# Which engine's queue carries the modulation weights: from GpSimd's own queue into SyncE's ordered list of loads

## The chip, the cores and the metric

The kernel runs on one core of a Trainium2 chip. The metric is the device time of one execution in microseconds (us); lower is better.

## The reference, cut to what matters

A sequence of 256 tokens with 1024 features passes through two networks of twelve stages in all: eight gated feed-forward stages and four mixers (two with attention and convolutions, a hybrid of sparse attention, a sliding-window attention). In the first six stages the norm ahead of a stage is shifted and scaled, and the result is gated, by vectors worked out from a condition `c`:

```
cond = silu(c)
for l in range(DEPTH):
    m = (cond @ w_mod[l] + b_mod[l]).reshape(bsz, 3, 3, D_MODEL)
    x = x + 0.5 * m[:, 0, 2] * swiglu(adaln_in(x, norm_g[l, 0], m, 0), w1, w3, w2)
    h = adaln_in(x, norm_g[l, 1], m, 1) @ w_in[l]
    ...
```

`w_mod` is 2 x 1024 x 9216 numbers: 18 vectors of 1024 values, each a product of `cond` with a 1024 x 1024 matrix. All is in float32. The feed-forward widths are 2752 and 2816, cut into 22 triples of 128 columns.

## The kernel before

**Weights.** The stage weights form one `stream` of 211 triples t, each of three blocks of 128 x 1024 floats (512 KB). In a feed-forward stage blocks 0 and 1 of a triple are 128 columns of w1 and w3, and block 2 is 128 rows of w2. Blocks 0 and 1 land together, as a "pair" (1 MB), in one of 3 slots of `land_p`; block 2, the "down" block (512 KB), lands in one of 3 slots of `land_d`. ScalarE (ACT) makes the rounded part `hi_p` or `hi_d` of a landed block (L1448), VectorE (DVE) makes the rest, `low_p` or `low_d` (L1963), and TensorE (PE) multiplies with both parts (L628, L629). ACT and DVE split the blocks in one fixed order, SPLITS.

**A step of a feed-forward stage.** In step j, DVE splits the down block of step j-1, multiplies gate by value (L2093), splits block 0 of the triple two ahead (j+2), makes `a_lo` (L2098), splits block 1 of triple j+2, and then works on the modulation blocks of this step. ACT goes through silu(j), block 0 of j+2, `a_hi`, block 1 of j+2, and the down block of j. Stage 2 has further DVE work in some steps, for the filter of a later mixer.

**Modulation blocks.** A block (g, k) holds 128 rows (k of 8) of vector g (of 18), 512 KB. `mod_block` has DVE multiply the landed block with the condition and sum it up along the row (L1796), one instruction per block, and count it in `mod_used`. Vectors 0 and 1 come at the start. MOD_AT says in which step of which feed-forward stage the others are worked on: stage 0 has 36 blocks in steps 3 to 20, two a step; stage 2 has 32 and stage 3 has 40, in steps 3 to 19; stage 5 has the 8 of vector 17. Twelve more, (6, 4) to (7, 7), are worked on inside mixer 1 (`mods_ab`), in four groups: (6, 4) to (6, 7), then (7, 0) to (7, 3), then, at the mixer's end, (7, 4) to (7, 7). The landed blocks live in 4 slots of `modw` (MODR), which are used in turn; those twelve live in 2 slots in the room of `biasT`.

**Who loads.** SyncE's queue (SP) issues vectors 0 and 1 and then the pairs and downs, in an order that `load_groups` works out beforehand by the time at which each one's slot should be free. Ahead of each, SP waits until the slot is free: for a pair until PE has finished the first products of the triple three before (`gu_ready`), for a down until a triple is used up (`triple_used`). GpSimd's queue (POOL) issues the blocks of vectors 2 to 17, by `load_mods`, each as soon as DVE has used the block that lay in its slot before:

```
pool.wait_ge(mod_used, n - held + 1)
if (g, k) in MOD_FIRST:
    pool.wait_ge(triple_used, FIRST[MOD_FIRST[g, k]])
pool.dma_start(mod_slot(g, k), wmod[g, k]).then_inc(mod_late[k % MODR], 16)
```

POOL does these in one order with its other work: vectors 2 and 3; then, once `rest_in` tells that the rest of the parameters has landed, six small steps on a table; vectors 4 to 6; once `rows_ready` tells that ACT has the bias rows, their way out to memory and back as the first set of `biasT` (L598, L607); vectors 7 to 16; two more sets of biases; vector 17; the last set. Both queues feed the same 16 DMA engines.

Of the kernel before, what the change touches and what calls it, by code (L numbers as in the profile page):

```python
# [17 lines left out]
KD = D // P  # L18
# [11 lines left out]
NPAIR = 3  # L30
NDOWN = 3
MODR = 4
# [36 lines left out]
FIRST = []  # L69
# [4 lines left out]
NT = _n  # L74
# [44 lines left out]
DOWN_NO = {t: n for n, t in enumerate(sorted(t for t, b in SPLITS if b == 2))}  # L119
DOWN_TRIPLES = sorted(DOWN_NO)  # L120
# [9 lines left out]
MOD_AT = {0: [[]] * 3 + spread(2, 7, 18, 4) + [[]], 2: [[]] * 3 + spread(8, 12, 17) + [[]] * 2,  # L130
          3: [[]] * 3 + spread(12, 17, 17) + [[]] * 2, 5: [[]] * 3 + spread(17, 18, 18) + [[]]}
RAW = (2, 3, 5)
MOD_FIRST = {min(some[0] for some in MOD_AT[i] if some): i for i in (2, 5)}
SHIFT0 = {1: [(1, k) for k in range(4)], 2: [(1, k) for k in range(4, KD)]}
_ab = iter([(6, k) for k in range(4, KD)] + [(7, k) for k in range(KD)])
MOD_AB = {(back, b): [next(_ab) for _ in range(count)] for back, b, count in AB_MODS}


def load_groups():

    pair_end, down_end = {}, {}
    for i, (kind, blocks) in enumerate(STAGES):
        f = FIRST[i]
        for n in range(-(-blocks // 3)):
            pair_end[f + n] = 3 * (f + n) + (2 if kind == "ffn" else 3.2)
            down_end[f + n] = min(3 * (f + n) + 9.0, 3 * (f + NFF) + 0.02 * n) if kind == "ffn" else 3 * (f + n) + 3.2
    freed = [(pair_end[t - NPAIR], "pair", t) for t in range(NPAIR, NT)]
    freed += [(down_end[DOWN_TRIPLES[n - NDOWN]] if n >= NDOWN else 0, "down", t) for t, n in DOWN_NO.items() if n]
    freed.sort(key=lambda load: load[0])
    groups = {(i, n): [] for i, (_, blocks) in enumerate(STAGES) for n in range(-(-blocks // 3))}  # L150
    for at, what, which in freed:
        t = int(at // 3)
        i = max(i for i in range(len(STAGES)) if FIRST[i] <= t)
        groups[i, t - FIRST[i]].append((what, which))
    return groups
# [36 lines left out]
def build(nc, stream, wmod, par, cst, cst0, xT, crow, out):  # L192
    scratch = nc.dram_tensor("bias_rows", (4, 16, 512), F32)
    with ExitStack() as ctx:
# [3 lines left out]
        def sem(name):  # L198
            return ctx.enter_context(nc.semaphore(name))
# [183 lines left out]
        hi_ready, lo_ready = sem("hi_ready"), sem("lo_ready")  # L383
        triple_used = sem("triple_used")
        mod_load = [sem(f"mod_load{i}") for i in range(2 * MODR)]
        mod_late = [sem(f"mod_late{i}") for i in range(MODR)]
        mod_used = sem("mod_used")
        cond_in = sem("cond_in")
        taps_out = sem("taps_out")
# [104 lines left out]
        @block.sync  # L494
        def _(sp):
            sp.dma_start(condb[:], bass.AP(crow.tensor, 0, [[0, P], [1, D]])).then_inc(cond_in, 16)
            def load_mod(g, k):

                if g:
                    sp.wait_ge(mod_used, k + 1)  # L500
                sp.dma_start(mod_slot(g, k), wmod[g, k]).then_inc(mod_load[k], 16)

            def load_pair(t):

                if t >= NPAIR:
                    old = max(i for i in range(NSTAGE) if FIRST[i] <= t - NPAIR)
                    if t - NPAIR < UNSHIFTED:
                        sp.wait_ge(bias0_mm, 1 if t == NPAIR else 2)
                    elif kinds[old] == "ffn":
                        sp.wait_ge(gu_ready, ffn_no[old] * NFF + t - NPAIR - FIRST[old] + 1)  # L510
                    else:
                        sp.wait_ge(triple_used, t - NPAIR + 1)
                w = D if half(t) else 2 * D
                sp.dma_start(land_p[:, t % NPAIR].rearrange("p b n -> p (b n)")[:, 0:w], stream[t, :, 0:w]).then_inc(land_load[t % NPAIR], 16)

            def load_down(t):

                n = DOWN_NO[t]
                if n >= NDOWN:
                    sp.wait_ge(triple_used, DOWN_TRIPLES[n - NDOWN] + 1)  # L520
                sp.dma_start(land_d[:, n % NDOWN], stream[t, :, 2 * D:3 * D]).then_inc(down_load[n % NDOWN], 16)

            load_pair(0)
            for k in range(2):
                load_mod(0, k)
            sp.dma_start(x[:], xT).then_inc(x_in, 16)
            sp.dma_start(par_s[:, 0:PAR_FIRST], par[:, 0:PAR_FIRST]).then_inc(par_in, 16)
            for k in range(2, KD):
                load_mod(0, k)
            load_pair(1)  # L530
            for k in range(4):
                load_mod(1, k)
            load_pair(2)
            load_down(0)
            for k in range(4, KD):
                load_mod(1, k)
            for i, (kind, blocks) in enumerate(STAGES):
                for n, t in enumerate(range(FIRST[i], AFTER[i])):
                    for what, which in LOADS[i, n]:
                        if what == "pair":  # L540
                            load_pair(which)
                        else:
                            load_down(which)
                    if i == 0 and n == 10:
                        sp.dma_start(par_s[:, PAR_FIRST:PAR_W], par[:, PAR_FIRST:PAR_W]).then_inc(rest_in, 16)
                        sp.dma_start(oh_s[0:99, :], cst0[0:99, 0:HOT // 2]).then_inc(cst0_in, 16)
                    if i == 0 and n == 15:
                        sp.dma_start(cst_s[:], cst).then_inc(cst_in, 16)
                    if i == 2 and n == 0:
                        sp.wait_ge(ssq_ready, 3)  # L550
                        sp.dma_start(late_s, cst0[:, HOT:CST0_W]).then_inc(decay_in, 16)
            for k, n in ((0, 2), (2, 2), (4, 2), (6, 1), (7, 1)):
                sp.wait_ge(affine_ready, KD * 6 + k + n)
                sp.dma_start(out[:, k:k + n, :], h[:, k:k + n, :]).then_inc(out_saved, 16)
            sp.wait_ge(out_saved, 80)
# [3 lines left out]
        def _(pool):  # L559
# [7 lines left out]
                ins.then_inc(tab_step, 1)  # L567
                pool.wait_ge(tab_step, n)

            def load_mods(first, last):  # L570

                for n in range(first, last):
                    g, k = n // KD, n % KD
                    held = 2 * MODR if n < 2 * KD + MODR else 2 if 6 * KD + 4 <= n < 8 * KD else MODR
                    pool.wait_ge(mod_used, n - held + 1)
                    if (g, k) in MOD_FIRST:
                        pool.wait_ge(triple_used, FIRST[MOD_FIRST[g, k]])
                    pool.dma_start(mod_slot(g, k), wmod[g, k]).then_inc(mod_late[k % MODR], 16)  # L578

            o1, o2 = PAR_AT["ng1"][0], PAR_AT["ng2"][0]  # L580
            pool.wait_ge(par_in, 16)
            g.tensor_scalar(par_s[:, o1:o1 + 48], par_s[:, o1:o1 + 48], TWICE, None, ALU.mult).then_inc(gains_set, 1)
            load_mods(2 * KD, 4 * KD)
            pool.wait_ge(rest_in, 16)
            g.tensor_scalar(ng63[:], par_s[:, o2:o2 + 48], ONCE, None, ALU.mult).then_inc(gains_set, 1)
            pool.wait_ge(gains_set, 2)
# [5 lines left out]
            table_step(4, g.tensor_copy(tab_b[64:96], tab_r[64:96]))  # L592
            table_step(5, g.tensor_tensor(tab_r[64:96], tab_r[64:96], tab_b[64:96], ALU.subtract))
            table_step(6, g.tensor_copy(tab_b[64:96], tab_r[64:96]))
            load_mods(4 * KD, 7 * KD)
            pool.wait_ge(rows_ready, 4)
            for which, n in enumerate((8, 8, 8, 16)):
                pool.dma_start(scratch[which, 0:n, :], f_rows[0:n, which, :]).then_inc(rows_saved, 16)  # L598
# [2 lines left out]
            for sets, before in (([(0, 0, 8)], None), ([(1, 0, 8), (2, 8, 8)], "cd"), ([(3, 0, 16)], "hy")):  # L601
                if before == "cd":
                    pool.wait_ge(conv_done, 8)
                elif before == "hy":
                    pool.wait_ge(pair_b, pair_no[STAGE_OF["hy"]] + 8)
                for which, at, count in sets:
                    pool.dma_start(biasT[:, at:at + count, :],  # L607
                                   bass.AP(scratch, which * 16 * 512, [[1, P], [512, count], [1, 384]])
                                   ).then_inc(bias_in, 16)
                if before is None:  # L610
                    load_mods(7 * KD, 17 * KD)
                elif before == "cd":
                    load_mods(17 * KD, 18 * KD)
            pool.wait_ge(bias_in, 64)


# [1120 lines left out]
        def _(dve):  # L1737
# [50 lines left out]
            def mod_block(g, k):  # L1788

                if g < 2:  # L1790
                    dve.wait_ge(mod_load[k], 16 * (g + 1))
                else:
                    dve.wait_ge(mod_late[k % MODR], (g - 2) * (16 * KD // MODR) + 16 * (k // MODR + 1))
                if k == 0 and g >= 2:
                    dve.wait_ge(mod_done, g - 1)
                v.scalar_tensor_tensor(mod_slot(g, k), mod_slot(g, k), 1.0, condb[:], ALU.mult, ALU.mult,  # L1796
                                       accum_out=macc[:, g % 2, k:k + 1]).then_inc(mod_used, 1)
                if k == KD - 1:
                    o = PAR_AT["bmod"][0]
                    dve.wait_ge(mod_used, g * KD + KD)  # L1800
                    v.tensor_tensor(modT[:, g, :], macc[:, g % 2, :], par_s[:, o + g * KD:o + (g + 1) * KD],
                                    ALU.add).then_inc(mod_done, 1)
# [919 lines left out]
```

## Time and profile before

| | |
|---|---|
| median of 3 runs | 1684.23 us (1684.08 to 1686.86) |
| the profiled execution | 1684.23 us |
| its span, first to last instruction | 1682.4 us |
| busy: PE, DVE, ACT, POOL | 88%, 82%, 59%, 5% of the span |
| DMA | 420.30 MB, 250 GB/s on average |

The median of the runs equals the profiled execution's own time, which is 1.8 us more than its span. A busy share is an average over stages with different limits. In the rows below, "SPq" and "POOLq" are sequencers that issue transfers; a bracket at the end of a row tells how long the engine had been idle before it, and what ended the idleness. A window's row has its borders and length in us, each engine's busy us, the granted TensorE clock as a share of full speed, the DMA engines' busy share and GB/s.

### The profile page before, as it was taken

To read this page: it belongs to the slowest core of one execution; us is meant where nothing else is said; L and a number is where in the kernel's file an instruction comes from. 1 tells how busy PE (TensorE), PEld (TensorE's weight loads), DVE (VectorE), ACT (ScalarE), POOL (GpSimd) and SP (SyncE) were. 2 spreads that over 40 slices of the span, in tenths; PEclk is the share of its full clock that TensorE was granted. 3 is DMA by queue.
4 is the path that set the end of the run, shared out by engine and by line. 5 is a ranking of instruction groups with operands and counts; after the bars stand their busy time and mean duration, and the time that the engine had idled before them with its cause. 6 is when DMAs were issued, how large, how long until landed. Compare 5 with 4: busy or idle time off the path is not lost.

```text
span 1682.4 us, 27728 instructions
## 1 busy us (share of the span) xinstructions
PE 1473.0 (88%) x11160; PEld 1404.2 (83%) x11160; DVE 1383.8 (82%) x2275; ACT 985.2 (59%) x1643; POOL 80.3 (5%) x152
## 2 busy tenths in 40 slices
PE   5896787778977988887899999899899999987997
PEld 4896776778977887766899999888899899867997
DVE  7597957789998998986788988796788888786986
ACT  4454545565566445653666766556666766676665
POOL 0012110001110110000000000000000000000000
PEclk8798988889998998999899999898899999999999
DMA  9499945559985996427697777434678677534773
GB/s 384 164 402 351 383 165 188 212 194 380 352 303 209 404 393 257 146 80 268 210 321 266 240 279 270 150 139 151 236 267 276 240 270 269 207 114 169 279 276 128
DMA packets 84972, 420.30 MB, mean 250 GB/s; under 512 B 9363, under 2 KB 9795, under 8 KB 58094
## 3 DMA queue, kind: packets, MB, share of 16 engines
q1 hardware_dynamic: 64478, 343.48, 56.0%
q0 software_dynamic: 20368, 75.06, 11.8%
q8 instruction: 89, 1.46, 0.3%
q14 instruction: 37, 0.30, 0.1%
HBM read 417.37 MB, written 1.13 MB: 249 GB/s over the span
## 4 chain that ended last, share of the span: by engine, by line
PE 51%; DVE 33%; DMA 8%; ACT 5%; issue 3%; POOL 1%; SPq 0%; DVEq 0%; POOLq 0%
PE pw L628 15%; PE pw L629 15%; DVE low_p L1963 10%; PE acc L628 8%; PE acc L629 8%; DVE modw L1796 5%; DVE low_d L1963 4%; DMA land_p<-stream 3%; DMA modw<-wmod 2%; DMA biasT<-wmod 2%; ACT hi_p L1448 1%; DVE proj L1943 1%; DVE gu L2093 1%; DVE a_lo L2098 1%; DVE x L2020 1%
## 5 line engine op out<-in xcount | busy, mean ns | idle before, releaser
L628 PE MATMUL pw<-h_hi,hi_p 128*128 128x256 f32 x2928 | 740.8, 291 | 54.6 <-DVE low_p L1963 37.4
L629 PE MATMUL pw<-h_lo,low_p 128*128 128x256 f32 x2928 | 731.1, 288 | 0.0
L628 PEld LDWEIGHTS pw<-h_hi,hi_p 128*128 128x128 f32 x2928 | 578.4, 198 | 71.1 <-issue 44.2
L629 PEld LDWEIGHTS pw<-h_lo,low_p 128*128 128x128 f32 x2928 | 578.3, 198 | 0.5 <-issue 0.2
L1963 DVE SCALAR_TENSOR_TENSOR low_p<-hi_p,land_p 128x1024 fp32r<-128x1024 f32 x418 | 507.5, 1221 | 71.4 <-ACT hi_p L1448 71.0
L1448 ACT ACTIVATE hi_p<-land_p 128x1024 fp32r<-128x1024 f32 x418 | 434.4, 1048 | 118.4 <-DMA land_p<-stream 118.2
L628 PE MATMUL acc<-a_hi,hi_d 128*128 128x256 f32 x1376 | 360.1, 296 | 59.0 <-DVE low_d L1963 58.6
L629 PE MATMUL acc<-a_lo,low_d 128*128 128x256 f32 x1376 | 355.8, 293 | 0.0
L628 PEld LDWEIGHTS acc<-a_hi,hi_d 128*128 128x128 f32 x1376 | 278.5, 202 | 66.5 <-issue 66.3
L629 PEld LDWEIGHTS acc<-a_lo,low_d 128*128 128x128 f32 x1376 | 279.1, 203 | 0.0
L1963 DVE SCALAR_TENSOR_TENSOR low_d<-hi_d,land_d 128x1024 fp32r<-128x1024 f32 x205 | 249.7, 1218 | 4.9 <-ACT hi_d L1448 4.8
L1448 ACT ACTIVATE hi_d<-land_d 128x1024 fp32r<-128x1024 f32 x209 | 218.2, 1045 | 2.9 <-DMA land_d<-stream 2.6
L1473 ACT ACTIVATE a_hi<-gu 128x256 fp32r<-128x256 f32 (+1 forms) x176 | 73.5, 418 | 170.3 <-DVE gu L2093 150.2
L1796 DVE SCALAR_TENSOR_TENSOR modw<-modw,condb 128x1024 f32<-128x1024 f32 x124 | 147.6, 1220 | 14.7 <-DMA modw<-wmod 14.6
L1466 ACT ACTIVATE gu<-gu 128x256 f32<-128x256 f32 x88 | 36.8, 418 | 149.0 <-DVE gu L2083 149.0
L2083 DVE TENSOR_TENSOR gu<-pw,rs 128x512 f32<-128x512 f32 x88 | 60.7, 690 | 62.3 <-PE pw L629 61.6
L578 POOL DMA_DIRECT2D modw<-wmod x116 | 61.7, 532 | 527.6 <-DVE modw L1796 509.6
L2098 DVE SCALAR_TENSOR_TENSOR a_lo<-gu,a_hi 128x256 fp32r<-128x256 f32 x163 | 68.4, 420 | 2.9 <-ACT a_hi L1473 2.9
L1469 ACT ACTIVATE gu<-pw 128x256 f32<-128x256 f32 (+1 forms) x79 | 29.4, 372 | 49.6 <-PE pw L629 49.6
L628 PE MATMUL pw<-h_hi,hi_d 128*128 128x256 f32 x120 | 33.3, 310 | 10.9 <-ACT proj L1548 9.1
L1796 DVE SCALAR_TENSOR_TENSOR biasT<-biasT,condb 128x1024 f32<-128x1024 f32 x20 | 24.1, 1225 | 22.4 <-DMA biasT<-wmod 22.1
L2093 DVE TENSOR_TENSOR gu<-gu 128x256 f32<-128x256 f32 x88 | 37.0, 420 | 4.5 <-ACT gu L1466 4.5
(356 smaller groups left out, 1767.9 us busy)
## 6 DMA issues: line engine op xcount, KB each, us to landing
land_p<-stream SPq DMA_DIRECT2D x207, 1024.0 KB, 5.2
land_d<-stream SPq DMA_DIRECT2D x209, 512.0 KB, 5.7
modw<-wmod POOLq DMA_DIRECT2D x116, 512.0 KB, 8.2
biasT<-wmod POOLq DMA_DIRECT2D x12, 512.0 KB, 4.7
biasT<-bias_rows POOLq DMA_DIRECT2D x3, 1536.0 KB, 9.2
modw<-wmod SPq DMA_DIRECT2D x8, 512.0 KB, 11.2
biasT<-wmod SPq DMA_DIRECT2D x8, 512.0 KB, 14.6
biasT<-bias_rows POOLq DMA_DIRECT2D x1, 3072.0 KB, 13.2
```

The source lines that it names most:

```text
L578: pool.dma_start(mod_slot(g, k), wmod[g, k]).then_inc(mod_late[k % MODR], 16)
L628: mm(o, lhs[0], rhs[0], start=start, stop=False, skip_group_check=True)
L629: return mm(o, lhs[1], rhs[1], start=False, stop=stop, skip_group_check=True)
L1448: fn(hi_block(t, b), land_block(t, b), ACT.Copy, scale=1.0 / TWICE).then_inc(hi_ready, 1)
L1466: fn(sig[:, j % 2, :], sig[:, j % 2, :], ACT.Silu).then_inc(silu_done, 1)
L1469: fn(sig[0:r, j % 2, :], pw[j % (LAG + 1)][0:r, 0:S], ACT.Silu).then_inc(silu_done, 1)
L1473: fn(a_hi[0:r, j % (LAG + 1), :], act_in[0:r, j % 2, :], ACT.Copy, scale=ONCE).then_inc(a_hi_ready, 1)
L1796: v.scalar_tensor_tensor(mod_slot(g, k), mod_slot(g, k), 1.0, condb[:], ALU.mult, ALU.mult, accum_out=macc[:, g % 2, k:k + 1]).then_inc(mo ...
L1963: v.scalar_tensor_tensor(fine[rows], hi[rows], -ONCE, land_block(t, b)[rows], ALU.mult, ALU.add).then_inc(lo_ready, 1)
L2083: v.tensor_tensor(gu[:, j % 2], pw[j % (LAG + 1)][:].rearrange("p (b s) -> p b s", b=2), rs[:].unsqueeze(1).to_broadcast([P, 2, S]), ALU.m ...
L2093: v.tensor_tensor(act_in[0:r, j % 2, :], sig[0:r, j % 2, :], up_half, ALU.mult).then_inc(gated_ready, 1)
L2098: v.scalar_tensor_tensor(low_act, act_in[0:r, j % 2, :], TWICE, a_hi[0:r, j % (LAG + 1), :], ALU.mult, ALU.subtract).then_inc(act_ready, 1)
```

## The change

SP issues all modulation blocks, as items of its ordered list; `load_mods` and the semaphores `mod_late` are gone, and POOL keeps the small table steps and the bias rows. The rule for when a slot is free is the same (the block 8, 4 or 2 before must have been used), and so are slots, sizes, the count of transfers and all work of the other engines. In the list a modulation block stands by an expected time: 0.1 after its slot is freed, but no earlier than three steps before its own step, and behind pairs and downs of the same time. An expected time counts blocks, three to a triple.

```
-MOD_FIRST = {min(some[0] for some in MOD_AT[i] if some): i for i in (2, 5)}
...
+    for (back, b), some in MOD_AB.items():
+        for g, k in some:
+            taken[g, k] = 3 * FIRST[1] + {2: 4.5, 3: 6.0, 8: 21.0}[back]
+    freed = [(pair_end[t - NPAIR], 0, "pair", t) for t in range(NPAIR, NT)]
+    freed += [(down_end[...] if n >= NDOWN else 0, 0, "down", t) for t, n in DOWN_NO.items() if n]
+    for i in MOD_AT:
+        for j, some in enumerate(MOD_AT[i]):
+            for g, k in some:
+                taken[g, k] = 3 * (FIRST[i] + j) + 2.6
+    for i in MOD_AT:
+        if i == 2:
+            for g, k in ((g, k) for some in MOD_AB.values() for g, k in some):
+                freed.append((max(3 * FIRST[1] + 0.1, taken[g - (k < 2), (k - 2) % KD] + 0.1), 1, "mod", (g, k)))
+        for j, some in enumerate(MOD_AT[i]):
+            for g, k in some:
+                early = 3 * (FIRST[i] + max(j - 3, 0)) + 2.7
+                freed.append((max(early, taken.get((g - (k < MODR), (k - MODR) % KD), 0) + 0.1), 1, "mod", (g, k)))
+    freed.sort(key=lambda load: load[0:2])
...
             def load_mod(g, k):
-                if g:
-                    sp.wait_ge(mod_used, k + 1)
-                sp.dma_start(mod_slot(g, k), wmod[g, k]).then_inc(mod_load[k], 16)
+                held = 2 * MODR if g * KD + k < 2 * KD + MODR else 2 if (6, 4) <= (g, k) < (8, 0) else MODR
+                if g * KD + k >= held:
+                    sp.wait_ge(mod_used, g * KD + k - held + 1)
+                for i in (2, 5):
+                    if (g, k) == min(some[0] for some in MOD_AT[i] if some):
+                        sp.wait_ge(triple_used, FIRST[i])
+                sp.dma_start(mod_slot(g, k), wmod[g, k]).then_inc(mod_load[k if g < 2 else k % MODR], 16)
...
                     for what, which in LOADS[i, n]:
-                        if what == "pair":
+                        if what == "mod":
+                            load_mod(*which)
+                        elif what == "pair":
...
-            def load_mods(first, last):
-                for n in range(first, last):
-                    ...
-            load_mods(2 * KD, 4 * KD)
-            load_mods(4 * KD, 7 * KD)
-                if before is None:
-                    load_mods(7 * KD, 17 * KD)
-                elif before == "cd":
-                    load_mods(17 * KD, 18 * KD)
```

Worked out, the new list reads, around step j = 5 of stage 2 (triple 36): ... down 36, pair 39, **(8, 7), (9, 0)**, down 37, pair 40, **(9, 1), (9, 2)**, down 38, pair 41, ... The bold blocks wait for DVE to have used those of the step just ended. In mixer 1 it reads: **(6, 4), (6, 5)**, down 23, down 24, pair 25, down 25, **(6, 6) to (7, 5)**, pair 26, down 26, pair 27, ...

## Rows read from the trace of the kernel before

**Rows 1.** Windows: the modulation steps of feed-forward 0, 2 and 3
```profile
core 0: us, PE busy (x) PEld busy (x) DVE busy (x) ACT busy (x) POOL busy (x), PEclk, DMA share, GB/s
81.90:202.80 120.90, 100.03 (x796) 97.57 (x794) 109.32 (x158) 60.51 (x84) 22.10 (x40) 0.96 0.99 387
...
372.30:485.60 113.30, 104.51 (x784) 97.69 (x784) 112.53 (x165) 59.94 (x86) 16.41 (x31) 0.95 0.95 365
...
537.20:651.30 114.10, 101.12 (x787) 98.98 (x785) 110.00 (x159) 57.32 (x80) 18.51 (x35) 0.96 1.00 396
```

**Rows 2.** Waits over the span: us in total, times, longest us
```profile
DVE biasT L1796 <- DMA biasT<-wmod: 22.1, 8, 10.3
...
DVE modw L1796 <- DMA modw<-wmod: 14.6, 9, 8.7
```

**Rows 3.** DVE's timeline, steps 4 to 6 of feed-forward 2
```profile
378.63 0.08 DVE L1796 DVE_READ_ACCUMULATOR modw<-modw,condb 128x1 f32 x1
378.63 1.22 DVE L1963 SCALAR_TENSOR_TENSOR low_d<-hi_d,land_d 128x1024 fp32r<-128x1024 f32 x1
...
385.05 1.22 DVE L1963 SCALAR_TENSOR_TENSOR low_d<-hi_d,land_d 128x1024 fp32r<-128x1024 f32 x1
...
386.52 1.22 DVE L1963 SCALAR_TENSOR_TENSOR low_p<-hi_p,land_p 128x1024 fp32r<-128x1024 f32 x1
```

**Rows 4.** POOL's timeline, same stretch
```profile
377.86 0.53 POOL L578 DMA_DIRECT2D modw<-wmod  x1 [4.75 <-DVE modw L1796]
```

**Rows 5.** SP's timeline, steps 3 and 4 of feed-forward 2: start us, us, engine
```profile
372.45 0.33 SPq L521 DMA_DIRECT2D land_d<-stream  x1
376.29 0.33 SPq L514 DMA_DIRECT2D land_p<-stream  x1
```

**Rows 6.** The tile modw: durations ns min/median/max of issuing; then issue to landing
```profile
L578 POOL DMA_DIRECT2D modw<-wmod x116: 528/528/752, 32.7 to 869.1; - x116
...
DMA to landing us min/median/max: 3.6/8.3/15.5
```

**Rows 7.** The tile land_d, issue to landing
```profile
DMA to landing us min/median/max: 3.5/5.7/20.1
```

**Rows 8.** DVE at the start, on blocks that SP had issued one behind another
```profile
15.67 1.23 DVE L1796 SCALAR_TENSOR_TENSOR modw<-modw,condb 128x1024 f32<-128x1024 f32 x1
...
20.88 1.22 DVE L1796 SCALAR_TENSOR_TENSOR biasT<-biasT,condb 128x1024 f32<-128x1024 f32 x1
```

**Rows 9.** ACT's timeline, the same stretch of feed-forward 2
```profile
381.49 1.04 ACT L1448 ACTIVATE hi_d<-land_d 128x1024 fp32r<-128x1024 f32 x1
...
383.37 1.06 ACT L1448 ACTIVATE hi_p<-land_p 128x1024 fp32r<-128x1024 f32 x1 [0.17 <-DMA land_p<-stream]
```

**Rows 10.** DVE's timeline at the stall of feed-forward 0
```profile
139.20 1.23 DVE L1796 SCALAR_TENSOR_TENSOR modw<-modw,condb 128x1024 f32<-128x1024 f32 x1 [8.71 <-DMA modw<-wmod]
```

**Rows 11.** DMA issues by line: KB each, us to landing
```profile
cst_s<-cst SPq DMA_DIRECT2D x1, 1792.0 KB, 13.6
...
par_s<-par SPq DMA_DIRECT2D x1, 699.0 KB, 10.6
```

**Rows 12.** The chain that ended last, in mixer 1: start us, us, what
```profile
225.96 1.89 ACT biasT L1314 x4
...
242.04 0.96 POOL biasT L607
...
265.34 7.42 DMA land_p<-stream
```

**Rows 13.** Mixer 1: timelines of SP, ACT, DVE and PE, one fence each
```profile
244.03 0.33 SPq L514 DMA_DIRECT2D land_p<-stream  x1
```
```profile
252.57 2.00 ACT L1448 ACTIVATE hi_p<-land_p 128x1024 fp32r<-128x1024 f32 x2 [8.69 <-DMA land_p<-stream]
```
```profile
254.16 1.23 DVE L1796 SCALAR_TENSOR_TENSOR biasT<-biasT,condb 128x1024 f32<-128x1024 f32 x1 [10.34 <-DMA biasT<-wmod]
```
```profile
256.57 0.55 PE L628 MATMUL pw<-h_hi,hi_d 128*128 128x256 f32 x1 [5.49 <-ACT proj L1548]
```

More of the change, by code:

```diff
@@ L139, in load_groups @@
 def load_groups():
-    pair_end, down_end = {}, {}
+    pair_end, down_end, taken = {}, {}, {}
     for i, (kind, blocks) in enumerate(STAGES):
@@ L146, in load_groups @@
             down_end[f + n] = min(3 * (f + n) + 9.0, 3 * (f + NFF) + 0.02 * n) if kind == "ffn" else 3 * (f + n) + 3.2
-    freed = [(pair_end[t - NPAIR], "pair", t) for t in range(NPAIR, NT)]
-    freed += [(down_end[DOWN_TRIPLES[n - NDOWN]] if n >= NDOWN else 0, "down", t) for t, n in DOWN_NO.items() if n]
-    freed.sort(key=lambda load: load[0])
+    for (back, b), some in MOD_AB.items():
+        for g, k in some:
+            taken[g, k] = 3 * FIRST[1] + {2: 4.5, 3: 6.0, 8: 21.0}[back]
+    freed = [(pair_end[t - NPAIR], 0, "pair", t) for t in range(NPAIR, NT)]
+    freed += [(down_end[DOWN_TRIPLES[n - NDOWN]] if n >= NDOWN else 0, 0, "down", t) for t, n in DOWN_NO.items() if n]
+    for i in MOD_AT:
[11 more added lines that the diff above has]
+    freed.sort(key=lambda load: load[0:2])
     groups = {(i, n): [] for i, (_, blocks) in enumerate(STAGES) for n in range(-(-blocks // 3))}
-    for at, what, which in freed:
+    for at, _, what, which in freed:
         t = int(at // 3)
@@ L385, in build @@
         mod_load = [sem(f"mod_load{i}") for i in range(2 * MODR)]
-        mod_late = [sem(f"mod_late{i}") for i in range(MODR)]
         mod_used = sem("mod_used")
@@ L568, in table_step @@
                 pool.wait_ge(tab_step, n)
-            def load_mods(first, last):
-                for n in range(first, last):
[L573 to L578, printed above, removed]
             o1, o2 = PAR_AT["ng1"][0], PAR_AT["ng2"][0]
@@ L1792, in mod_block @@
                 else:
-                    dve.wait_ge(mod_late[k % MODR], (g - 2) * (16 * KD // MODR) + 16 * (k // MODR + 1))
+                    dve.wait_ge(mod_load[k % MODR], (g - 1) * (16 * KD // MODR) + 16 * (k // MODR + 1))
                 if k == 0 and g >= 2:
```

## The prediction

> **What bounds the kernel now.** I read the windows by stage first, since the change touches only the first half: in the modulation steps of feed-forward 0, 2 and 3 DVE is busy 109.3 of 120.9, 112.5 of 113.3 and 110.0 of 114.1 us, and the DMA engines 0.99, 0.95 and 1.00 of the time [rows 1]. These stretches sit near two limits at once. TensorE is not one: its clock is granted at 0.95 to 0.96 of full speed there and it has 9 to 21 us to spare. Then the waits: DVE waits 22.1 + 14.6 us for blocks in all [rows 2]; POOL, which issues them, waits for slots, and nothing urgent stands behind it in its queue. So 36.7 us is the most that better timed blocks could give back. Last the timelines of one steady step: where SP, POOL, DVE and ACT stand to each other decides what a wait in SP's queue costs.
>
> **The change, part by part.**
>
> *The wait that moves.* A block of step j+2 may be issued once DVE has used that of step j. Call M the moment when DVE ends the blocks of a step; for step 4 of feed-forward 2 that is 378.71 (378.63 + 0.08) [rows 3]. POOL issued the first of the next two at 377.86, 0.3 us after DVE had used the first block [rows 4], so at M - 0.85. SP had issued the down block that follows these two in the new list at 372.45, and the pair behind it at 376.29 [rows 5]. Now SP stands before the two blocks until M, and behind them in its queue are the next down and pair, whose own slots are already free. For these ACT waits, for ACT DVE, and for DVE again SP: a ring that was not there before.
>
> *Its length.* A single 512 KB block lands 3.6 us after issue at best, from POOL [rows 6], and 3.5 from SP [rows 7]. Blocks issued one behind another on SP come every 1.30 us (15.67 to 20.88, four intervals) [rows 8], 403 GB/s. From the first issue, at M - 0.85: first block 3.6, second 4.9, down 6.2, pair (two blocks) 8.8. The down lands at M + 5.35, where ACT used it at 381.49 = M + 2.8 [rows 9], but DVE wants its half only after the next step, at 385.05 = M + 6.34 [rows 3]; ACT is done with it at M + 6.4, so that costs nothing. The pair lands at M + 7.95; ACT needs 1.05 us, so DVE can start on it at M + 9.0. It did so at 386.52 = M + 7.81 [rows 3]. DVE is late by 1.2 us on each turn of the ring, and a turn spans two steps (two rings run interleaved): 0.6 us a step, if no other work fills it. A plain step takes DVE 6.42 us (378.63 to 385.05) [rows 3]; it becomes 7.0.
>
> *Feed-forward 0.* 17 steps took 120.9 us, 7.11 each: 6.42 of work and a stall. The stall is that blocks (4, 0) ff. stood in POOL's queue behind the landing of the parameters and the table steps, and DVE sat 8.7 us [rows 10]. On SP they don't stand behind that; the stall goes. What is late next is the ring: 17 x 7.0 = 119. To it come the transfers of parameters and constants, 699 and 1792 KB or 2.55 MB [rows 11], which SP issues in the midst of two turns and which push the pair behind them in full: 2.55 MB / 403 GB/s = 6.3. Together 125.3, **+4.4**. A bound from below: 387 GB/s x 120.9 us [rows 1] at 403 GB/s is 116.1 us, so no more than 4.8 us can be won here.
>
> *Feed-forward 2.* 16 steps, 16 x 0.6 = 9.6. But the window's 113.3 us exceed 16 plain steps (one has a block less: 101.6) by 11.7 us of the filter's work, in about half the steps; such work fills the ring's gap. I take half: **+5** (0 to 9.6).
>
> *Feed-forward 3.* 38 blocks in 16 steps, 0.375 more a step, each 1.14 us of DVE: 7.0 + 0.43 = 7.43, times 16 = 118.9 against 114.1 [rows 1]: **+4.8**. It was 7.13 a step and not 6.84, since DVE waited for blocks now and then; that is in the ring already.
>
> *Mixer 1.* The way of the bias rows out and back ended with L607 at 242.04, held behind the issue of (6, 7), though ACT had the rows at 227.85 [rows 12]; it moves up by some 9 us, and frees (7, 0), which DVE awaited for 10.3 us, to 254.16 [rows 13], while it landed beside the bias and pair 26. I put (7, 0) at 246 and DVE through (7, 3) at 254.6, 8 us earlier. But pair 26, issued at 244.03 [rows 13], now stands behind (7, 5), which waits for the use of (7, 3). The group's first issue is at 253.6, its pair lands 7.5 us later (3.6 + 1.3 + 2.6), at 261.1, where ACT's 8.7 us wait for it ended at 252.57 [rows 13]. ACT is 8.5 us late, and so is its copy that PE awaits: PE's product goes from 256.57 [rows 13] to 265.1. The next one, some 3.5 us later, at 268.6, releases pair 27, which was issued at 265.34, within 1 us of its release [rows 12]: 4 us later. Pair 27 then flies about 2 us faster than its 7.42 [rows 12], as no blocks are with it. **+2** (-4 to +5): one stall is traded for another.
>
> *At nothing.* SP's 128 more issues of 0.33 us: SP waits most of the span; where it stands just behind DVE they are in the ring as issue to landing. POOL saves 128 issues of 0.53 us [rows 6]; it is no one's bound. The blocks that are no longer fetched ahead at the starts of feed-forward 2, 3 and 5 land in time still: their places in the list are three steps ahead. In feed-forward 5 a slot has been free for a dozen steps, so SP doesn't stand. Stages 6 to 11 have no blocks and stay.
>
> The Trainium skill ("SBUF — State Buffer", "SBUF: two separate sides") says that a transfer issued by GpSimd can starve while DVE holds a port that the two share, and that from SyncE it would not. By that rule the move would win part of DVE's 36.7 us. The trace doesn't bear it out: POOL's issue takes 528 ns at the least and in the median, beside a DVE that is 99% busy, and the best landing is 3.6 us against 3.5 from SP [rows 1, 6, 7].
>
> **Sum.** 4.4 + 5 + 4.8 + 2 = +16.2 us. The profiled execution took 1684.23 us (span 1682.4 and 1.8 around it), which is the median of the runs: 1684.2 + 16.2 = 1700.4, said as 1700.
>
> **The rivals.**
>
> *Faster: the ring is short enough.* It decides by when the pair of a group lands: up to M + 6.7 ACT and DVE are not late (7.81 - 1.05), and I forecast 7.95. If so, the stalls alone count: feed-forward 0 gives 4.8 (the bytes' bound), feed-forward 3 its waits for blocks, about 3.8 (114.1 - 110.0 idle), mixer 1 up to 9: 17.6, 1667 us. For it speaks that DVE's stall is real and POOL's order its only cause; against it that 1.5 to 2.1 MB stand between M and the pair's landing, at a rate that the start shows.
>
> *No change: who issues is of no account.* Downs and pairs lie ready one to two steps before use, and the waits in SP's queue only eat that reserve. It needs reserve of some 6 us; ACT took pair 39 0.17 us after idling for its landing [rows 9], so there is none. 1684 us. [...]
>
> *Worse: the groups run into each other.* With all four transfers of a step sent at once and 0.95 to 1.00 of the DMA time already used, a group may start behind the rest of the last one. modw's median landing is 8.3 us against 3.6 at best [rows 6]. Each us by which a pair lands later costs 0.5 us in each of 49 steps, 24 us: 1724.
>
> **Chances and range.** Ring as priced 0.52 (1690 to 1712 by its own bounds), worse 0.19, faster 0.20, no change 0.09. A measurement of this kernel can tell 0.2% (3.4 us) from no change. By the cases: faster 0.20, within 0.09, slower 0.71. The range goes from 1670 (most of the gain) to 1722 (most of the extra us).
>
> **What the changed profile would show.** SP's queue: waits for DVE's modw of some 3 to 5 us in each of about 50 steps, where there were none; down and pair issued within 1 us after M, together. ACT's waits for land_p grow from a few us to 20 or more in feed-forward 0, 2 and 3; DVE waits for hi_p there. DVE's 8.7 us stall is gone, and so is the 10.3 us one. POOL's L607 is issued about 9 us after the rows are ready rather than at 242. Pair 26 issued behind (7, 5). Modulation windows: about 125, 118 and 119 us long. What would make me wrong: pairs that land before M + 6.7, or a mixer 1 that is shorter by more than 4 us.

## The result and the profile after

The changed kernel takes 1736.51 us (median of 4 runs, 1734.52 to 1738.09) against 1684.15 (1683.22 to 1686.86) for the kernel before on the same chip: a ratio of 1.0307, 95% interval 1.0290 to 1.0325. It is 52 us slower. The forecast had the direction and 16 us of it; the end of its range was 1722. The lines of code of the other engines' work are three higher than before (L1796 is now L1799, L1448 is L1451, L1963 is L1966, L628 is L631); the bias transfer L607 is L614. SP's issues are L518 (blocks), L531 (pairs) and L538 (downs).

The same three windows as in [rows 1], with the same columns, from M of step 3 to M of the last step with blocks in the stage, in the profile of the kernel after (M, as in the prediction, is the moment when DVE ends the blocks of a step):

```profile
82.73:221.19 138.46, 108.24 (x803) 104.47 (x802) 110.06 (x159) 62.27 (x85) 2.27 (x8) 0.93 0.92 343
391.93:522.03 130.10, 109.26 (x785) 101.35 (x784) 113.65 (x167) 60.81 (x86) 0.00 (x0) 0.92 0.89 319
573.68:701.70 128.02, 104.93 (x787) 100.85 (x786) 110.48 (x160) 58.79 (x80) 0.00 (x0) 0.95 0.94 353
```

Against [rows 1] feed-forward 0 is 17.6 us longer, feed-forward 2 16.8, feed-forward 3 13.9. DVE's busy time hardly moved (110.1, 113.7 and 110.5 us), so what was added is idle time of DVE; the same bytes pass at 343, 319 and 353 GB/s instead of 387, 365 and 396. The granted TensorE clock is 0.93, 0.92 and 0.95 there against 0.96, 0.95 and 0.96; PE has more idle time than before (30, 21 and 23 us against 21, 9 and 13), so that isn't where the time goes. Between the windows: 82.73 stands against 81.90, +0.8 up to step 3; mixer 1 with the steps at its edges (221.19 to 391.93, 170.7 us) stands against 169.5, +1.2; from 701.70 to the end 1031.8 us stand against 1031.1, +0.7. Together that is 51.0 of the 51.1 us between the spans (1733.5 and 1682.4); 48.3 of them lie in the three windows.

Who waits. First SP's waits, then the waits on transfers over the whole span, in the profile after (us in total, times, longest); then three rows of the same view of the profile before:

```profile
SPq L518 <- DVE modw L1799: 301.1, 103, 10.3
```
```profile
ACT hi_p L1451 <- DMA land_p<-stream: 154.8, 64, 20.7
...
ACT hi_d L1451 <- DMA land_d<-stream: 144.0, 51, 7.7
...
DVE low_p L1966 <- ACT hi_p L1451: 101.2, 71, 11.8
...
DVE low_d L1966 <- ACT hi_d L1451: 29.9, 23, 5.2
...
DVE biasT L1799 <- DMA biasT<-wmod: 13.6, 7, 4.4
```
```profile
ACT hi_p L1448 <- DMA land_p<-stream: 118.2, 40, 20.6
...
DVE low_p L1963 <- ACT hi_p L1448: 71.0, 36, 12.0
...
ACT hi_d L1448 <- DMA land_d<-stream: 2.6, 4, 1.5
```

SP stands 301 us for DVE, 282 of them in the three windows, where before it issued no block there. The 14.6 us in which DVE waited for modw [rows 2] are down to 0.9; in their place DVE waits for ACT's halves (30 us more for low_p), and ACT for the stream: 37 us more for the pairs and 141 us more for the downs, which it takes first.

One group in feed-forward 2, at the step that [rows 3] to [rows 9] show of before. M is 398.36 here (398.28 + 0.08). SP's timeline, then ACT's, then DVE's:

```profile
397.25 1.47 SPq L518 DMA_DIRECT2D modw<-wmod  x2
398.76 0.43 SPq L538 DMA_DIRECT2D land_d<-stream  x1
399.24 0.43 SPq L531 DMA_DIRECT2D land_p<-stream  x1
```
```profile
400.50 1.06 ACT L1451 ACTIVATE hi_p<-land_p 128x1024 fp32r<-128x1024 f32 x1 [2.19 <-DMA land_p<-stream]
...
405.50 1.06 ACT L1451 ACTIVATE hi_d<-land_d 128x1024 fp32r<-128x1024 f32 x1 [2.69 <-DMA land_d<-stream]
407.95 1.06 ACT L1451 ACTIVATE hi_p<-land_p 128x1024 fp32r<-128x1024 f32 x1 [1.11 <-DMA land_p<-stream]
```
```profile
398.28 0.08 DVE L1799 DVE_READ_ACCUMULATOR modw<-modw,condb 128x1 f32 x1
...
401.59 1.23 DVE L1966 SCALAR_TENSOR_TENSOR low_p<-hi_p,land_p 128x1024 fp32r<-128x1024 f32 x1 [1.76 <-ACT hi_p L1451]
...
409.04 1.22 DVE L1966 SCALAR_TENSOR_TENSOR low_p<-hi_p,land_p 128x1024 fp32r<-128x1024 f32 x1 [0.88 <-ACT hi_p L1451]
```

The first block goes out at M - 1.1, the down at M + 0.4, the pair at M + 0.9, in this order in nearly every step. ACT takes each as it lands: the down at 405.50 = M + 7.1, the pair at 407.95 = M + 9.6, with idle time before both. DVE starts on the pair 1.09 us after that. The 401.59 shows the same for the group before: its pair landed at 400.5, and DVE's next M but one came 6.1 us after that (406.57). This recurs: from M of step j to M of step j + 2 the kernel takes the landing of the pair of step j's group, counted from M, plus 6.1 us. For step 3 of feed-forward 0 that is 9.39 + 6.10 = 15.49, as measured. It holds within 0.1 us in 23 of the 46 groups that have blocks behind them (11 of 16, 6 of 15 and 6 of 15). In 20 it is longer, by up to 2.9 us, mostly where DVE has a third block or work for the filter, and in three about 1 us shorter. So the first steps alternate (6.42, 9.07, 6.42, 8.90 us), and the mean of two follows the landing. Over the stage pairs land on average at M + 10.3, 9.5 and 9.4 in feed-forward 0, 2 and 3 and the mean step is 8.14, 8.13 and 8.00 us.

Mixer 1 after. First the chain's line for the bias rows and POOL's timeline at their last transfer, answering to [rows 12], then the timelines of SP, ACT and PE, answering to [rows 13]:

```profile
244.34 1.89 ACT biasT L1317 x4
```
```profile
253.44 0.96 POOL L614 DMA_DIRECT2D biasT<-bias_rows  x1 [4.26 <-DMA bias_rows<-biasT]
```
```profile
253.09 20.96 SPq L518 DMA_DIRECT2D biasT<-wmod  x8
274.09 0.43 SPq L531 DMA_DIRECT2D land_p<-stream  x1
...
287.61 0.33 SPq L531 DMA_DIRECT2D land_p<-stream  x1
```
```profile
280.48 2.00 ACT L1451 ACTIVATE hi_p<-land_p 128x1024 fp32r<-128x1024 f32 x2 [19.46 <-DMA land_p<-stream]
```
```profile
283.84 0.55 PE L631 MATMUL pw<-h_hi,hi_d 128*128 128x256 f32 x1 [14.42 <-ACT proj L1551]
```

DVE's 10.3 us wait for (7, 0) [rows 13] is gone (the longest for biasT is 4.4), but pair 26 stands behind eight issues of blocks and goes out at 274.09; ACT's 8.7 us of idle time before it have become 19.5. Counted from the end of feed-forward 0 it is issued 11.7 us later than before (52.9 against 41.2), pair 27 3.9 us later (66.4 against 62.5), and mixer 1 ends 1.2 us later.

### The profile page after: what moved, and what is told of

Its sections match the earlier page's. It is cut to its first block, busy times and chain, and to the rows that moved or that the text cites. A ratio compares the mean times of both kernels' runs of the same rounds, so it can differ in the third digit from the quotient of the medians.

```text
span 1733.5 us, 27728 instructions
## 1 busy us (share of the span) xinstructions
PE 1484.0 (86%) x11160; PEld 1411.6 (81%) x11160; DVE 1386.3 (80%) x2275; ACT 988.7 (57%) x1643; POOL 9.6 (1%) x24
## 3 DMA queue, kind: packets, MB, share of 16 engines
q0 software_dynamic: 1936, 7.95, 1.3%
## 4 chain that ended last, share of the span: by engine, by line
PE 50%; DVE 26%; DMA 14%; ACT 7%; issue 2%; SPq 1%; DVEq 0%
PE pw L631 15%; PE pw L632 15%; DMA land_p<-stream 11%; PE acc L631 8%; DVE low_p L1966 8%; PE acc L632 8%; DVE modw L1799 4%; DVE low_d L1966 3%; ACT hi_p L1451 2%; DMA biasT<-wmod 2%; DMA land_d<-stream 1%; DVE proj L1946 1%; PE acc L941 1%; DVE biasT L1799 1%; ACT hi_d L1451 1%
## 5 line engine op out<-in xcount | busy, mean ns | idle before, releaser
L631 PE MATMUL pw<-h_hi,hi_p 128*128 128x256 f32 x2928 | 745.9, 293 | 62.8 <-DVE low_p L1966 45.4
L631 PEld LDWEIGHTS pw<-h_hi,hi_p 128*128 128x128 f32 x2928 | 581.1, 198 | 82.2 <-issue 45.5
L1966 DVE SCALAR_TENSOR_TENSOR low_p<-hi_p,land_p 128x1024 fp32r<-128x1024 f32 x418 | 507.3, 1221 | 101.5 <-ACT hi_p L1451 101.2
L1451 ACT ACTIVATE hi_p<-land_p 128x1024 fp32r<-128x1024 f32 x418 | 434.6, 1049 | 155.0 <-DMA land_p<-stream 154.8
L631 PE MATMUL acc<-a_hi,hi_d 128*128 128x256 f32 x1376 | 366.6, 300 | 76.7 <-DVE low_d L1966 76.2
L632 PE MATMUL acc<-a_lo,low_d 128*128 128x256 f32 x1376 | 362.0, 297 | 0.0
L631 PEld LDWEIGHTS acc<-a_hi,hi_d 128*128 128x128 f32 x1376 | 283.4, 206 | 85.1 <-issue 85.1
L1451 ACT ACTIVATE hi_d<-land_d 128x1024 fp32r<-128x1024 f32 x209 | 219.0, 1048 | 144.0 <-DMA land_d<-stream 144.0
L632 PEld LDWEIGHTS acc<-a_lo,low_d 128*128 128x128 f32 x1376 | 284.0, 206 | 0.0
L1966 DVE SCALAR_TENSOR_TENSOR low_d<-hi_d,land_d 128x1024 fp32r<-128x1024 f32 x205 | 249.5, 1218 | 30.2 <-ACT hi_d L1451 29.9
L1799 DVE SCALAR_TENSOR_TENSOR modw<-modw,condb 128x1024 f32<-128x1024 f32 x124 | 146.9, 1218 | 0.9 <-DMA modw<-wmod 0.9
L631 PE MATMUL pw<-h_hi,hi_d 128*128 128x256 f32 x120 | 31.7, 300 | 17.9 <-ACT proj L1551 16.6
L2096 DVE TENSOR_TENSOR gu<-gu,pw 128x256 f32<-128x256 f32 (+1 forms) x79 | 32.8, 415 | 9.8 <-ACT gu L1472 9.4
L631 PEld LDWEIGHTS pw<-h_hi,hi_d 128*128 128x128 f32 x120 | 23.8, 198 | 20.4 <-issue 19.2
```

The lines of the kernel that those rows point to most:

```text
L631: mm(o, lhs[0], rhs[0], start=start, stop=False, skip_group_check=True)
L632: return mm(o, lhs[1], rhs[1], start=False, stop=stop, skip_group_check=True)
L1451: fn(hi_block(t, b), land_block(t, b), ACT.Copy, scale=1.0 / TWICE).then_inc(hi_ready, 1)
L1966: v.scalar_tensor_tensor(fine[rows], hi[rows], -ONCE, land_block(t, b)[rows], ALU.mult, ALU.add).then_inc(lo_ready, 1)
L2096: v.tensor_tensor(act_in[0:r, j % 2, :], sig[0:r, j % 2, :], up_half, ALU.mult).then_inc(gated_ready, 1)
```

## The experiments

The first four ran on one chip beside the kernel before (1686.33 us, 17 runs, 1680.96 to 1691.25), the other three on another (1685.57 us, 9 runs, 1679.55 to 1690.5).

**Only the wait.** POOL issues the blocks as before. SP waits for the slot of each block of a feed-forward stage at the place where the change issues it, and issues nothing there.

```
+                freed.append((max(early, taken.get(...) + 0.1), 1, "hold", (g, k)))
+            def hold(g, k):
+                held = ...
+                sp.wait_ge(mod_used, g * KD + k - held + 1)
```

> The kernel before, blocks issued by GpSimd as ever, but SyncE stands at the places where the change puts feed-forward blocks until their slots are free, and issues nothing there. Ring theory: down and pair go out at M + 0.1 and M + 0.5 (M: VectorE ends the blocks of a step) beside the same two blocks, and must share the transfer engines with them; nearly all of the loss is there, 1715 to 1735 us. Rival (the loss comes from the blocks standing ahead of the pair in one queue): a pair in a queue of its own lands by M + 6.7 and little is lost, under 1695 us.

Measured: 1740.38 us (4 runs, 1735.19 to 1742.56), ratio 1.0335 (1.0308 to 1.0361). Its windows:

```profile
83.07:224.55 141.48, 106.42 (x801) 102.36 (x800) 109.85 (x158) 62.06 (x85) 18.90 (x40) 0.93 0.89 339
394.28:523.08 128.80, 105.75 (x785) 98.08 (x784) 113.52 (x167) 60.80 (x86) 16.46 (x31) 0.95 0.86 326
574.16:704.07 129.91, 105.78 (x787) 102.38 (x786) 110.31 (x161) 58.61 (x80) 18.58 (x35) 0.93 0.91 347
```

The whole loss is there with no block on SP: the three windows are 20.6, 15.5 and 15.8 us longer than in [rows 1]. The rival is out. The time lies 5 us above what the ring theory gave, as the pairs land later than forecast here too, on average at M + 9.8, 9.4 and 9.6. So what costs is when down and pair go out relative to the blocks. The Trainium skill ("DMA: Bandwidth & Descriptors", "Issuing engines are not separate DMA queues") says that transfers started by any engine end up on the same DMA engines, and that another issuer saves only the time of issuing. These two kernels agree with it: blocks from POOL or from SP, ratios of 1.0335 and 1.0307 with overlapping intervals, once the waits are the same.

**SP issues, but the blocks stand behind.** The kernel after, with the expected time of each feed-forward block 2.4 later in SP's list, which puts it behind the next step's down and pair.

```
-                freed.append((max(early, taken.get(...) + 0.1), 1, "mod", (g, k)))
+                freed.append((max(early, taken.get(...) + 0.1) + 2.4, 1, "mod", (g, k)))
```

> SyncE issues all blocks as in the change, but the feed-forward blocks stand 2.4 later in the list: behind the down and the pair that they held back. Ring theory (what costs is that a down and a pair wait for VectorE to use a block, and how late the pair then lands): no hold, so the 48 us of feed-forward 0, 2 and 3 go; what stays is mixer 1 (+1 us) and the vanished stall of feed-forward 0 (up to -5 us): 1680 to 1687 us. Rival (the queue itself: blocks on SyncE's queue land later or slow what shares their queue, whoever waits): stays at 1720 or more.

Measured: 1679.23 us (8 runs, 1674.39 to 1682.54), ratio 0.9959 (0.9942 to 0.9975). The windows, and SP's timeline beside two lines of DVE's in feed-forward 3:

```profile
82.71:197.09 114.38, 101.33 (x803) 99.35 (x802) 109.21 (x159) 62.20 (x85) 4.59 (x8) 0.97 1.02 405
367.99:482.30 114.31, 103.45 (x785) 96.94 (x784) 112.66 (x166) 59.69 (x86) 0.00 (x0) 0.97 0.94 357
533.42:643.58 110.16, 98.48 (x787) 96.16 (x786) 109.65 (x160) 57.65 (x80) 0.00 (x0) 0.98 1.02 408
```
```profile
538.59 0.33 SPq L531 DMA_DIRECT2D land_p<-stream  x1
538.96 1.24 SPq L518 DMA_DIRECT2D modw<-wmod  x2
540.51 0.33 SPq L538 DMA_DIRECT2D land_d<-stream  x1
544.35 0.33 SPq L531 DMA_DIRECT2D land_p<-stream  x1
```
```profile
539.76 0.08 DVE L1799 DVE_READ_ACCUMULATOR modw<-modw,condb 128x1 f32 x1
...
546.18 1.22 DVE L1799 SCALAR_TENSOR_TENSOR modw<-modw,condb 128x1024 f32<-128x1024 f32 x1
```

Down and pair leave when their own slots come free: the pair of 544.35 goes 3.1 us before M (the step's third block ends at 546.18 + 1.22 = 547.40) rather than 0.9 us after. Pairs land at M + 6.6, 4.0 and 3.9 on average. SP still waits 171.9 us for modw, and no loss comes of it. Feed-forward 0 takes 114.4 us against 120.9, feed-forward 3 110.2 against 114.1, feed-forward 2 1.0 more. In the first and the third the DMA engines carry 405 and 408 GB/s, the rate that the forecast took as the bound (403). The rival is out, and the median is 0.8 us under the range of the ring theory. Blocks issued by SP are no handicap then: this version is 0.4% faster than the kernel before and has the lowest median of all that ran (its interval overlaps that of the next kernel).

**The stall alone.** The kernel before, with POOL issuing group 4 ahead of its wait for the parameters.

```
-            load_mods(2 * KD, 4 * KD)
+            load_mods(2 * KD, 5 * KD)
...
-            load_mods(4 * KD, 7 * KD)
+            load_mods(5 * KD, 7 * KD)
```

> The kernel before with one thing changed in GpSimd's order: vector 4 is issued ahead of the wait for the parameters and the table steps. It takes VectorE's 8.7 us stall of feed-forward 0 away and nothing else. If that stall was on the path: 1675 to 1680 us, no more than 4.8 us won, as the DMA engines are busy 0.99 of that stretch. Rival (the stall only gave the transfers time to catch up): 1684 us, no difference.

Measured: 1681.90 us (10 runs, 1676.58 to 1682.99), ratio 0.9971 (0.9954 to 0.9987).

```profile
83.64:201.97 118.33, 102.09 (x795) 100.03 (x793) 109.32 (x159) 60.12 (x84) 23.67 (x40) 0.94 1.01 400
```

Without DVE's 8.7 us [rows 10] the window is 118.3 us against 120.9: 2.6 us won. The DMA engines are at 1.01 of the time there, so the larger part of the stall had only let the transfers catch up. The median is 4.4 us under that of the kernel before on this chip, between the two theories: the stall was on the path, but only for a part of its length.

**Down and pair first, then the blocks.** SP waits for the blocks' slots at the change's places, then issues down and pair, then the blocks.

```
+                freed.append((at, 1, "hold", (g, k)))
+                freed.append((at + 2.4, 1, "mod", (g, k)))
```

> SyncE issues all blocks and stands for VectorE at the same places as in the change, but then issues down and pair first and the blocks behind them. Down and pair alone land within 6.1 us of the first one's issue in the quiet stretches of the trace, so the pair at M + 6.2, before the M + 6.7 at which the ring begins to cost: ring theory 1685 to 1692 us. Rival (standing costs by itself, as all work on the DMA engines is bunched into one part of a step): 1715 us or more.

Measured: 1715.79 us (4 runs, 1714.70 to 1717.63), ratio 1.0185 (1.0164 to 1.0206). Against the 1.0307 of the kernel after that gives back 40% of the loss, not nearly all: the ring theory's 1685 to 1692 us is missed, and the rival's number holds. Feed-forward 0 (125.0 us) and 2 (115.0) did as expected, 4.1 and 1.7 us over before; feed-forward 3 took 21.6 us more. The waits within its window (547.01 to 682.74):

```profile
DVE modw L1808 <- DMA modw<-wmod: 25.0, 11, 3.4
ACT hi_p L1460 <- DMA land_p<-stream: 20.0, 17, 2.0
ACT hi_d L1460 <- DMA land_d<-stream: 18.2, 16, 1.9
```

Pairs land at M + 6.6 there, sooner than in the two other stages (8.6 and 7.1), so the ring isn't it; blocks are late, by about as much as the stage lost. This stage spreads 40 blocks over 17 steps, so some steps take three, and with four slots one of the blocks must be issued and land within one step.

**The same, with the urgent blocks in front.** A block that DVE takes in the very next step keeps its place ahead of down and pair.

```
-                freed.append((at + 2.4, 1, "mod", (g, k)))
+                freed.append((at if taken[g, k] - at < 3 else at + 2.4, 1, "mod", (g, k)))
```

> The kernel that holds SP at the blocks' old places and issues down and pair first, then the blocks (1715.8 us, of which 21.6 us more than in the kernel before fell into the third feed-forward stage), but blocks that DVE needs in the very next step keep their place ahead of the down and the pair. They are one in most of the third stage's groups and none in the first and second. Theory A (the loss in the third stage came from blocks that land late, of DVE's waits for blocks there 25.0 us): those waits go to under 5 us, the third stage costs 4 to 10 us over the kernel before instead of 21.6, and the time is 1697 to 1705 us. Theory B (it came from the pair's landing behind the blocks of the step before): no gain, 1712 to 1722 us.

Measured: 1699.52 us (6 runs, 1691.17 to 1703.61), ratio 1.0078 (1.0052 to 1.0104). In the window of feed-forward 3 (549.57 to 665.04, 115.5 us against 114.1 before) no wait of DVE for modw is left:

```profile
ACT hi_d L1460 <- DMA land_d<-stream: 34.5, 16, 3.6
ACT hi_p L1460 <- DMA land_p<-stream: 19.1, 16, 2.5
```

The 21.6 us are 1.4, fewer than the 4 to 10 that theory A left. Late blocks were the cause of that loss, so the rival of the last run had the number without the reason. What this kernel still loses is spread: 3.1, 2.6 and 1.4 us in the three windows, and in its profile 4.7 us in mixer 1 and its edges.

**One train.** The kernel after, but SP waits for the slots of all blocks of a step before it issues the first.

```
+                freed.append((at, 0.5, "hold", (g, k)))
                 freed.append((at, 1, "mod", (g, k)))
```

> The kernel after, but SP waits for the slots of all blocks of a step before it issues the first of them, so that blocks, down and pair go out as one train at M+0.1 to M+1.6, where in the kernel after the first block goes at M-0.8 and the rest from M on. Theory A (the forecast's landing was too short because the queue is half empty between the first block and the rest: only one transfer is outstanding there): a train without the hole takes the 8.8 us of the forecast, the pair lands at M+8.9 instead of M+9.4 to 10.3, and the three stretches give back 0.2 to 0.7 us per step: 1705 to 1727 us. Theory B (the group takes 9.5 to 11 us from its first issue to the pair's landing wherever it starts): the pair lands at M+10 to M+11, each step is 0.2 to 0.5 us longer than in the kernel after, 1746 to 1762 us.

Measured: 1748.36 us (4 runs, 1745.59 to 1750.40), ratio 1.0366 (1.0345 to 1.0386). The group of step 3 in feed-forward 0, SP and ACT (M = 83.71; the pair before had landed 2.3 us earlier):

```profile
83.78 0.81 SPq L520 DMA_DIRECT2D modw<-wmod  x2
84.63 0.43 SPq L545 DMA_DIRECT2D land_d<-stream  x1
85.10 0.43 SPq L538 DMA_DIRECT2D land_p<-stream  x1
```
```profile
91.26 1.06 ACT L1460 ACTIVATE hi_d<-land_d 128x1024 fp32r<-128x1024 f32 x1 [4.67 <-DMA land_d<-stream]
93.73 1.06 ACT L1460 ACTIVATE hi_p<-land_p 128x1024 fp32r<-128x1024 f32 x1 [1.14 <-DMA land_p<-stream]
```

Theory A forecast 1705 to 1727 us and fell; B's 1746 to 1762 us holds the time, though not its claim that the group takes equally long wherever it starts. From the first issue to the pair's landing this group takes 9.9 us (median 9.8 in feed-forward 0 and 9.6 in feed-forward 2), in the kernel after 10.5 (10.6 and 10.6). So the gap between the first block and the rest costs 0.6 to 1.0 us, and 0.8 to 1.1 us more than the forecast's 8.8 remain in an unbroken train. In feed-forward 3, where a third of the groups have three blocks, nothing is won (10.6 in both). What the train wins is less than the 1.1 us by which it starts later.

**One block behind.** The kernel after, with the last block of each step behind the next down and pair, unless it is the step's only one or DVE wants it in the very next step.

```
+    freed = [(at + 2.4 if what == "mod" and last.get(at) == which and many.count(at) > 1 and taken[which] - at > 3 else at, ...)
```

> The kernel after, but of each step's two or three blocks the last stands in SP's list behind the down and the pair of the next step instead of ahead of them. SP still waits at the first block's slot, so down and pair still go out no earlier than M-0.8, but with one block less ahead of them and with no wait for the second slot. Theory A (what costs is the landing of the pair, and two steps last 6.05 us more than the pair's landing counted from M): 0.5 MB less ahead of the pair and an issue 0.9 us earlier give a landing at M+6 to M+7, steps of 6.4 to 7.1 us, and a time of 1680 to 1695 us. Theory B (what costs is SP's standing for DVE itself, which it does here in as many steps): the steps stay at 7.9 to 8.1 us and the time at 1728 to 1740 us.

Measured: 1705.86 us (4 runs, 1700.22 to 1712.76), ratio 1.0125 (1.0085 to 1.0165). SP's wait, and the window of feed-forward 0:

```profile
SPq L522 <- DVE modw L1803: 267.8, 60, 9.5
```
```profile
81.79:207.85 126.06, 102.83 (x796) 99.26 (x795) 109.68 (x158) 61.98 (x84) 3.10 (x8) 0.95 0.97 374
```

B is out: SP stands for DVE 268 us against 301, and yet some 30 us of the 52 are gone. A gave too good a time: the pairs land at M + 8.8, 7.9 and 8.1 rather than 6 to 7. The first group of feed-forward 0, which starts alone, lands its pair at M + 7.4 already, and from then on the block that was put behind is still on its way when the next group starts (the first two land 3.4 and 2.7 us after the next group's first issue). How much that adds was not measured by itself. It is the same error of size as in the prediction, made again.

All kernels side by side: for each of the three stages the mean landing of the pair after M, over the groups that have blocks, and the mean length of a step, both in us, from each kernel's profile:

| kernel | feed-forward 0 | 2 | 3 | median us |
|---|---|---|---|---|
| blocks behind | 6.6, 6.73 | 4.0, 7.14 | 3.9, 6.89 | 1679.2 |
| the stall alone | 4.7, 6.96 | 4.3, 7.23 | 2.4, 7.05 | 1681.9 |
| before | 3.3, 7.11 | 4.1, 7.08 | 2.5, 7.13 | 1684 to 1686 |
| urgent in front | 8.5, 7.30 | 7.3, 7.24 | 7.8, 7.22 | 1699.5 |
| one behind | 8.8, 7.42 | 7.9, 7.56 | 8.1, 7.47 | 1705.9 |
| pair first | 8.6, 7.36 | 7.1, 7.19 | 6.6, 8.48 | 1715.8 |
| after | 10.3, 8.14 | 9.5, 8.13 | 9.4, 8.00 | 1736.5 |
| only the wait | 9.8, 8.32 | 9.4, 8.05 | 9.6, 8.12 | 1740.4 |
| one train | 10.6, 8.27 | 9.7, 8.19 | 10.2, 8.45 | 1748.4 |

Up to a landing at about M + 7 the step stays between 6.7 and 7.2 and doesn't follow the landing; from there to the kernel after it grows by 0.4 to 0.5 us for each us. The one exception, pair first in feed-forward 3, is the stage with the late blocks.

## Why the prediction was right in direction and wrong in size

*The ring was right.* SP stands before the blocks until M, and down and pair leave behind them at M + 0.4 and M + 0.9. That wait alone, with the blocks still on POOL, makes 1740 us.

*Its length was wrong, and this is the step that failed.* The prediction let the group land at 3.6, 4.9, 6.2 and 8.8 us after its first issue, by the 1.30 us spacing at the kernel's start [rows 8], and so the pair at M + 7.95. The first issue was right within 0.3 us (M - 1.11). The landing was not: 10.5 to 10.6 us after it, M + 9.4 to 9.5. About half of the difference is the gap while only one block is out and the second slot is still in use, which an even spacing leaves out; about half remains in a train without a gap. In the group of step 3 in feed-forward 0 the DMA engines are busy 0.58 of the time from 84 to 86 us, around the landing of its first block (same columns as above):

```profile
84.00:86.00 2.00, 2.00 (x19) 2.00 (x18) 2.00 (x4) 1.37 (x2) 0.00 (x0) 1.00 0.58 188
```

By the prediction's own rule (0.5 us a step for each us) pairs that land 1.44, 1.56 and 1.43 us later (feed-forward 0 without its four disturbed groups) cost 1.44 x 0.5 x 17 = 12.2, 1.56 x 0.5 x 16 = 12.5 and 1.43 x 0.5 x 16 = 11.4 us, 36 together; the three terms fell short by 48.3 - 14.2 = 34. The rule that turns lateness into time was right within 2.3 us in each stage, what was put in wasn't.

*Terms.* Feed-forward 0: 17.6 measured, 4.4 forecast. The stall of 8.7 us went as forecast, the lead of before over after shrinking from 10.4 to 0.2 us between steps 10 and 11. The parameters and constants were forecast at 6.3 us: the four groups that they disturb land 3.6 us later than the others (12.3 to 13.7 against 9.4), x 0.5 x 4 = 7.2. Feed-forward 2: 16.8, forecast 5, above even the upper end of 9.6; 3: 13.9, forecast 4.8. Mixer 1: 1.2, forecast 2, and by the way described: the 10.3 us stall gone, pair 26 behind (7, 5), pair 27 about 4 us later (3.9). ACT is 9.5 us late for pair 26, forecast 8.5. One number in it was loose: the bias rows' last transfer is issued 7.2 us after ACT has the rows (246.2 to 253.4), not 9.

*The down at nothing.* It was forecast at M + 5.35 and lands at M + 6.8 to 7.6, with ACT done a us later, beyond the M + 6.34 at which DVE wants it. DVE waits for it 11.9 + 5.2 + 7.8 us in the three windows. In the 23 groups in which two steps are the pair's landing plus 6.1 it is no further term: it stands within these two steps and shortens the wait for the pair. It isn't free everywhere: of the chain that ended last, transfers of land_p make up 38, 26 and 47% in the three windows, and those of land_d 5 and 11% in the first two. What it costs by itself was not separated.

*"A turn spans two steps, two rings run interleaved"*: borne out, but not from the start. In steps 3 to 6 of feed-forward 0 only one ring binds, and the lateness falls into every second step; in steps 10 to 13 and 15 to 18 the 6.1 us hold for four groups in a row, so both do. The mean is the same.

*Signs.* The stalls of 8.7 and 10.3 us are gone, and pair 26 goes behind (7, 5). SP waits 282 us in the windows, 5.8 a step, where 3 to 5 were forecast. ACT's waits for land_p are 21.3, 15.7 and 19.4 us, near the forecast 20, but those for land_d, not forecast, are 51.2, 43.8 and 46.3. The windows are 138, 130 and 128 us long rather than 125, 118 and 119.

*Rivals.* The gains behind "faster" exist and are small: 2.6 us in feed-forward 0 with the stall alone, and 6.5 and 3.9 us in feed-forward 0 and 3 when the blocks stand behind. The threshold of M + 6.7 fits: two plain steps are 12.84 us, and less the 6.1 us that is a landing at M + 6.74; the table has kernels on both sides of it and none that would narrow it. "No change" is refuted by the run with only the wait. "Worse, the groups run into each other", 1724 us, came nearest in time. Its mechanism is in the traces, but it isn't what the forecast mostly missed. First issues of steps 3 and 4 of feed-forward 0 in the kernel after, and ACT on their pairs:

```profile
81.62 1.47 SPq L518 DMA_DIRECT2D modw<-wmod  x2
...
88.04 1.47 SPq L518 DMA_DIRECT2D modw<-wmod  x2
```
```profile
92.15 1.06 ACT L1451 ACTIVATE hi_p<-land_p 128x1024 fp32r<-128x1024 f32 x1 [1.19 <-DMA land_p<-stream]
...
98.43 1.06 ACT L1451 ACTIVATE hi_p<-land_p 128x1024 fp32r<-128x1024 f32 x1 [1.12 <-DMA land_p<-stream]
```

The second group starts 4.1 us before the first one's pair lands, and its own pair lands 6.3 us behind that pair: five blocks at 1.26 us each, one unbroken stream. Over the stages the pair before lands 1.2 to 1.9 us after M on average, within the next group's flight. But the group of step 3 starts alone and takes 10.5 us too. Of the other groups with two blocks, leaving out the four disturbed ones, those that start less than 2 us before the pair ahead has landed take 10.3 us (median), those that start more than 3.4 us before it 10.8.

Open: why an unbroken train of 2.5 MB needs 6.4 us from the first block's landing to the pair's (2 MB, 330 GB/s) where at the start the same queue kept 403 GB/s. The trace shows where the us is lost: in the train of step 3 the second block lands 2.7 us after the first, and after it the down and the pair follow by 1.3 and 2.5 us, as forecast. In the train of step 5 it is the down that comes 2.7 us behind the block before it. What holds up that one transfer no run shows.

## What to carry to other kernels

A queue of transfers that an engine issues in order must be sorted by when each *may* go, not by when it is wanted: what stands behind a wait for the consumer inherits that wait. Here moving the same issues behind the transfers that were free already turned +3.1% into -0.4%. When such a group is costed, take its landing from a group that starts from an idle queue, with its gaps, not from the spacing within a full stream, and ask whether the group ahead has landed by then; and move urgent transfers, with few slots, back to the front.

## What was not expected of the hardware

One queue was enough: issued by SP alone, with the blocks behind down and pair, the transfers ran at 405 and 408 GB/s over 110 us and more, against 387 and 396 with two issuers [rows 1], and 400 with two issuers and the stall gone. A 2.5 MB group issued within 1.7 us needed 9.6 to 9.9 us until its end. And an engine's long wait says nothing by itself: 172, 268 and 301 us of SP's waiting for modw went with 1679, 1706 and 1737 us, and what differed was what stood behind it.
